# Differential attention in a two-layer decoder trunk: two small key blocks side by side in one pair of PSUM banks and one probability tile

## The edit

Before, `att_units` gave a list of units. After, `att_tiles` gives a list of tiles of one or two units. In head 0 a key block of the first half (256 queries) and one of the second half share a tile, the second at columns 256 to 511. In the other heads the diagonal unit of 384 columns and that of 128 columns share one, and the unit of 256 columns comes before them. Over the kernel 334 units become 266 tiles. Scores of a tile are issued together and have one mark, the probabilities of a tile are used together, and the banks are free after the tile's last exponential. The number of matmuls, exponentials and masks and their sizes stay as they are.

```diff
-def att_units(S, hd):
-    out = []
+def att_tiles(S, hd):
     if hd == 0:
+        lists = []
         for j in range(2):
             qs = 2 * S + j
             kbs = [kb for kb in range(2 * qs + 2) if SLOPES[0] * (256 * qs - (128 * kb + 127)) <= 130.0]
+            us = []
             for kb in kbs:
                 off = 128 if kb == 2 * qs + 1 else 0
-                out.append((kb, j * 256 + off, j * 256 + 256, kb >= 2 * qs, 2 * qs + 1 - kb, kb == kbs[0], kb == kbs[-1]))
-    else:
-        n = 4 * S + 4
-        for kb in range(n):
-            off = max(0, kb - 4 * S) * 128
-            out.append((kb, off, 512, kb >= 4 * S, 4 * S + 3 - kb, kb == 0, kb == n - 1))
-    return out
+                us.append((kb, j * 256 + off, j * 256 + 256, j * 256 + off, kb >= 2 * qs, 2 * qs + 1 - kb))
+            lists.append(us)
+        a, z = lists
+        return [([a[i]] if i < len(a) else []) + [z[i]] for i in range(len(z))]
+    n = 4 * S + 4
+    one = lambda kb, o=None: (kb, max(0, kb - 4 * S) * 128, 512, max(0, kb - 4 * S) * 128 if o is None else o, kb >= 4 * S, 4 * S + 3 - kb)
+    return [[one(kb)] for kb in range(n - 3)] + [[one(n - 2)], [one(n - 3), one(n - 1, 0)]]
...
 def pe_s(e):
-            for n, (s, hd, i, (kb, c0, c1, diag, ab, fst, fin)) in enumerate(B.units):
-                k = e.take(('sc', b, n), B.sbk, 2, freed=[('ex', b, n)])
+            for n, (s, hd, fst, fin, us) in enumerate(B.units):
+                k = e.take(('sc', b, n), B.sbk, 2, freed=[('ex', b, n, len(us) - 1)])
...
-                for c in range(2):
-                    rows = slice((hd % 2) * 64 + c * 32, (hd % 2) * 64 + c * 32 + 32)
-                    o = e.run(e.matmul(ps[:, k + c, c0:c1], kT[rows, hd // 2, kb * 128:(kb + 1) * 128], B.qT[rows, hd // 2, s * 512 + c0:s * 512 + c1]))
-                o.then_inc(*e.mark('sc', b, n))
+                for kb, c0, c1, o, diag, ab in us:
+                    for c in range(2):
+                        rows = slice((hd % 2) * 64 + c * 32, (hd % 2) * 64 + c * 32 + 32)
+                        i = e.run(e.matmul(ps[:, k + c, o:o + c1 - c0], kT[rows, hd // 2, kb * 128:(kb + 1) * 128],
+                                           B.qT[rows, hd // 2, s * 512 + c0:s * 512 + c1]))
+                i.then_inc(*e.mark('sc', b, n))
                 yield
...
 def act_s(e):
-                e.run(e.activation(B.PT[n % len(B.PT)][:, :, c0:c1], ps[:, k:k + 2, c0:c1], AF.Exp, bias=alibi(hd, ab))).then_inc(*e.mark('ex', b, n))
-                yield
+                for m, (kb, c0, c1, o, diag, ab) in enumerate(us):
+                    cols = slice(o, o + c1 - c0)
+                    e.run(e.activation(B.PT[n % len(B.PT)][:, :, cols], ps[:, k:k + 2, cols], AF.Exp, bias=alibi(hd, ab))).then_inc(*e.mark('ex', b, n, m))
+                    yield
...
 def pool_s(e):                       # one mask for each diagonal unit, as before
+                        e.wait_ge(*e.at('ex', b, n, m))
...
 def pe_pv(e):
-                e.wait_ge(*e.at('mk' if diag else 'ex', b, n))
                 pt = B.PT[n % len(B.PT)]
...
+                for m, (kb, c0, c1, o, diag, ab) in enumerate(us):
+                    e.wait_ge(*e.at('mk' if diag else 'ex', b, n, m))
...
+                    for c in range(2):
+                        for qb in range(c0 // 128, c1 // 128):
+                            p0 = o + qb * 128 - c0
+                            i = e.run(e.matmul(ps[:, k + c, qb * 65:qb * 65 + 65], pt[:, c, p0:p0 + 128], vb[:, kb, hd, 0:65],
+                                               start=fst and m == 0 and qb == 0, stop=fin and m == len(us) - 1 and qb == 3))
+                i.then_inc(*e.mark('pv', b, n))
                 yield
```

More of the change, by code:

```diff
@@ L691, in __init__ @@
                 for hd in range(4):
-                    for i, u in enumerate(att_units(2 * h + s, hd)):
-                        self.units.append((s, hd, i, u))
+                    tiles = att_tiles(2 * h + s, hd)
+                    for i, us in enumerate(tiles):
+                        self.units.append((s, hd, i == 0, i == len(tiles) - 1, us))
     blocks = [Block(b) for b in range(4)]
@@ L1810, in act_s @@
                 e.wait_ge(*e.at('sc', b, n))
-                e.run(e.activation(B.PT[n % len(B.PT)][:, :, c0:c1], ps[:, k:k + 2, c0:c1], AF.Exp, bias=alibi(hd, ab))).then_inc(*e.mark('ex', b, n))
-                yield
+                for m, (kb, c0, c1, o, diag, ab) in enumerate(us):
+                    cols = slice(o, o + c1 - c0)
+                    e.run(e.activation(B.PT[n % len(B.PT)][:, :, cols], ps[:, k:k + 2, cols], AF.Exp, bias=alibi(hd, ab))).then_inc(*e.mark('ex', b, n, m))
+                    yield
     def pool_s(e):
         for b, B in enumerate(blocks):
[L1816 to L1821, removed]
+            for n, (s, hd, fst, fin, us) in enumerate(B.units):
+                for m, (kb, c0, c1, o, diag, ab) in enumerate(us):
+                    if diag:
+                        p = B.PT[n % len(B.PT)][:, :, o:o + 128]
+                        e.wait_ge(*e.at('ex', b, n, m))
+                        e.run(e.tensor_tensor(p, p, Ub.unsqueeze(1).to_broadcast([128, 2, 128]), ALU.mult)).then_inc(*e.mark('mk', b, n, m))
+                        yield
     def pe_pv(e):
         for b, B in enumerate(blocks):
-            for n, (s, hd, i, (kb, c0, c1, diag, ab, fst, fin)) in enumerate(B.units):
-                if i == 0:
+            for n, (s, hd, fst, fin, us) in enumerate(B.units):
+                if fst:
                     k = e.take(('acc', b, s, hd), [6], 2, freed=[('oV', b, s, hd)])
@@ L1829, in pe_pv @@
                         e.wait_ge(*w)
-                e.wait_ge(*e.at('mk' if diag else 'ex', b, n))
                 pt = B.PT[n % len(B.PT)]
[L1832 to L1838, removed]
+                for m, (kb, c0, c1, o, diag, ab) in enumerate(us):
+                    e.wait_ge(*e.at('mk' if diag else 'ex', b, n, m))
+                    if kb // 8 == B.h:
+                        e.wait_ge(*(e.at('va', b, 7) if kb % 2 else e.at('vd', b, 6)))
+                    for c in range(2):
[4 more added lines that the diff above has]
+                i.then_inc(*e.mark('pv', b, n))
                 yield
@@ L1844, in dve_o @@
         for b, B in enumerate(blocks):
-            last = {(s, hd): n for n, (s, hd, i, u) in enumerate(B.units)}
+            last = {(s, hd): n for n, (s, hd, fst, fin, us) in enumerate(B.units)}
             e.wait_ge(*e.at('lam', B.li, 5))
```

## The computation

```python
def diff_attn_mixer(h, ...):            # L = 2048, 4 heads, q and k of 2 x 32, v of 64
    q = rms_norm(q.reshape(b, L, 4, 2, 32), q_norm_w); k = rms_norm(k..., k_norm_w)
    slopes = exp2(-8 * arange(1, 5) / 4)                  # 0.25, 1/16, 1/64, 1/256
    s = einsum('bqhcd,bkhcd->bhcqk', qi, k) * 32 ** -0.5  # c = 0, 1: two score maps a head
    bias = where(dist >= 0, -slopes * dist, -inf)         # dist = query position - key position
    p = softmax(s + bias)
    a = p[:, :, 0] - lam * p[:, :, 1]
    o = einsum('bhqk,bkhd->bqhd', a, v)
    ...

for i in range(2):
    h = rms_norm(x, norm1_w[i]); proj = h @ w_in[i]       # (2048, 1024) @ (1024, 2564)
    x = x + concat[gmlp(pa), mamba2_ssd(pb), pool(pc), diff_attn(pd)] @ w_out[i]
    h = rms_norm(x, norm2_w[i])
    x = x + (silu(h @ ffn_w_gate[i]) * (h @ ffn_w_up[i])) @ ffn_w_down[i]   # D_FF = 2816
```

## The kernel as it stood

| What | us |
|---|---|
| time, median of 3 (lowest, highest) | 1815.76 (1813.79, 1816.13) |
| the profiled execution: its own time | 1811.55 |
| its span on the slowest core | 1810.0 (other cores 1786.7 to 1805.3) |
| PE busy, 93% of the span | 1677.5 |
| DVE busy, 59% | 1068.3 |
| ACT busy, 45% | 813.1 |
| POOL busy, 35% | 625.9 |
| score matmuls (L1797), 668 of them | 115.5 |
| exponentials (L1811), 334 in five groups of tiles | 97.1 + 84.9 + 82.5 and two small groups |

### Its profile

How to read it: one execution, slowest core, us unless ns; L and a number is a source line. 1 busy time by engine, 2 the same in 40 slices (tenths; PEclk the granted TensorE clock), 3 DMA queues, 4 the chain that set the end, 5 groups by cost and what they waited for, 6 DMA issues and landing times.

```text
span 1810.0 us, 25444 instructions; the slowest of 8 cores (1786.7 to 1810.0 us)
## 1 busy us (share of the span) xinstructions
PE 1677.5 (93%) x10140; PEld 767.3 (42%) x10140; DVE 1068.3 (59%) x1975; ACT 813.1 (45%) x1220; POOL 625.9 (35%) x835
## 2 busy tenths in 40 slices
PE   3986987999999999799999997899999999999998
PEld 1443433444444444444444443444444444444443
DVE  3688355885643357577675556477675234565555
ACT  1666733334568745124436733333535768211110
POOL 3377844533224312144342632044432323300000
PEclk9987688999999999899999999899999999999999
DMA  9502777044192026940453426921437302954433
GB/s 156 70 1 50 166 134 93 1 71 70 25 163 36 13 73 123 175 70 1 70 88 59 88 75 97 189 47 24 65 57 136 48 1 36 198 103 72 70 47 105
DMA packets 123477, 143.29 MB, mean 79 GB/s; under 512 B 9168, under 2 KB 91616, under 8 KB 123360
## 3 DMA queue, kind: packets, MB, share of 16 engines
q0 software_dynamic: 100912, 99.07, 37.2%
q1 hardware_dynamic: 22448, 42.60, 7.5%
HBM read 223.95 MB, written 16.78 MB: 133 GB/s over the span
## 4 chain that ended last, share of the span: by engine, by line
PE 81%; DVE 6%; DMA 6%; POOL 4%; ACT 2%; issue 1%; SPq 0%; DVEq 0%; ACTq 0%; POOLq 0%
PE ps L2035 31%; PE ps L2015 15%; PE ps L1058 14%; PE ps L1935 6%; PE ps L1797 5%; PE ps L1836 4%; DMA s_wx<-w_in 3%; PE ps L1411 2%; DMA s_mix<-w_in 2%; DVE s_hT L1958 1%; DMA s_x<-w_in 1%; POOL s_mix L1029 1%; PE ps L1998 1%; DMA s_x<-xT 0%; PE ps L1567 0%
## 5 line engine op out<-in xcount | busy, mean ns | idle before, releaser
L2035 PE MATMUL ps<-s_hT,s_ring 128*128 128x512 bf16 x2816 | 672.5, 383 | 5.4 <-DVE s_x L2086 3.7
L2035 PEld LDWEIGHTS ps<-s_hT,s_ring 128*128 128x128 bf16 x2816 | 262.9, 98 | 299.7 <-issue 10.2
L2015 PE MATMUL ps<-s_act,s_ring 128*128 128x512 bf16 x1408 | 338.2, 381 | 6.1 <-DVE s_act L2076 4.8
L2086 DVE TENSOR_TENSOR s_x<-s_x,ps 128x512 f32<-128x512 f32 x384 | 254.3, 684 | 70.3 <-PE ps L2015 66.5
L2061 ACT ACTIVATE s_sg<-ps 128x512 f32<-128x512 f32 x176 | 104.7, 596 | 332.4 <-PE ps L2035 332.0
L2070 DVE SCALAR_TENSOR_TENSOR s_sg<-s_sg,ps 128x512 f32<-128x512 f32 x176 | 120.6, 686 | 223.4 <-ACT s_sg L2061 223.0
L2015 PEld LDWEIGHTS ps<-s_act,s_ring 128*128 128x128 bf16 x1408 | 128.7, 98 | 151.9 <-DVE s_act L2076 7.0
L1058 PE MATMUL ps<-s_hT,s_x 128*128 128x512 bf16 x768 | 180.5, 384 | 8.2 <-DMA s_x<-w_in 8.2
L2076 DVE SCALAR_TENSOR_TENSOR s_act<-s_sg,ps 128x512 bf16<-128x512 f32 x176 | 120.8, 686 | 76.8 <-PE ps L2035 75.5
L1797 PE MATMUL ps<-s_x,s_k 32*128 32x512 bf16 (+3 forms) x668 | 115.5, 347 | 6.6 <-ACT s_x L1811 2.2
L1811 ACT ACTIVATE s_pt<-ps,s_cF 128x1024 bf16<-128x1024 f32 (+3 forms) x109 | 97.1, 891 | 45.5 <-PE ps L1797 43.9
(11 more groups left out here) (286 smaller groups left out, 2380.6 us busy)
## 6 DMA issues: line engine op xcount, KB each, us to landing
s_ring<-ffn_w_gate POOLq DMA_DIRECT2D x20, 1024.0 KB, 13.9
s_ring<-ffn_w_up POOLq DMA_DIRECT2D x20, 1024.0 KB, 10.3
s_ring<-ffn_w_down POOLq DMA_DIRECT2D x20, 1024.0 KB, 9.1
s_x<-w_in POOLq DMA_DIRECT2D x12, 1024.0 KB, 20.1
s_x<-xT SPq DMA_DIRECT2D x8, 1024.0 KB, 15.6
xspill<-s_x SPq DMA_DIRECT2D x8, 1024.0 KB, 13.9
s_x<-xspill SPq DMA_DIRECT2D x8, 1024.0 KB, 11.4
out<-s_x SPq DMA_DIRECT2D x32, 256.0 KB, 3.6
```

The source lines that it names most:

```text
L2015: i = e.run(e.matmul(ps[:, k, :], wd[:, jb, c * 128:(c + 1) * 128], actr[:, a % NACT, :], start=(jb == 0), stop=(jb == n - 1)))
L2035: i = e.run(e.matmul(ps[:, k, :], wt[:, c, jb * 128:(jb + 1) * 128], hT[:, S // 2, s, c, :], start=c == 0, stop=c == 7))
L2086: e.run(e.tensor_tensor(x, x, ps[:, e.bank('dn', f, g, S, c), :], ALU.add)).then_inc(*e.mark('xa', f, g, S, c))
```

## Timing with the edit

The edit saved 1.1% of the run time.

The changed kernel takes 1794.09 us (median of 4 runs), the kernel before 1815.95 us (median of its 4 runs by then); the ratio is 0.9888, with a 95% interval of 0.9868 to 0.9908, or 20 us less. On another chip, later, the ratio was 0.9903 (0.9883 to 0.9924).

A forecast was written before the change was run, and what follows sets the result against it. The prediction took TensorE's own work as the limit in the later blocks and, in block 0, a chain without FFN filler; 1815.8 - 7 - 1 was rounded to 1809 us, with a range of 1797 to 1820 us.

The forecast's parts named there:

- The sum: Whole kernel: 1815.8 us less 7 for the later blocks and 1 for block 0, rounded to 1809 us.
- Which limit holds: Later blocks' attention: FFN matmuls fill every gap, TensorE is busy 118.4 of 120 us and its own work sets the time.
- The price of a join: Each turn costs about 0.10 us; a join saves one or both, so 54 later joins give 5 to 11 us, taken as 7.
- The deduction for second masks: Later blocks: 7 us taken from 5 to 11, some lost where joined tiles wait for second masks, 0.24 us per wait.
- Block 0: First block, no FFN filler: 14 joins slightly shorten the chain of exponential, mask and value matmuls, perhaps 1 us, no more.
- the other side: Joined tiles wait for both exponentials and masks, 0.1 to 0.2 us per join beyond savings: 1822 us; slower by over 0.2%: 0.16.
- The scatter of the order: Everything around the change: the new static order adds a scatter of a few microseconds of its own.

## Review

### Why the prediction was wrong

**The measured outcome and its cause.** The kernel became 1.1% faster, 1815.95 to 1794.09 us; forecast were 1809 us and a range of 1797 to 1820. The largest cause is the one named in the forecast, at more than its size: 68 times less, TensorE makes a visit to the 32-row scores between 128-row matmuls, and each visit costs two turns, one in and one out. On one chip the kernels before, changed, and changed with one 128-row matmul between the two units of every joined tile (every engine's order otherwise kept) ran together. The changed one had gained 18 us, and the added matmuls took 11 us of them back (ratio 0.9963 instead of 0.9903), 1.8 us of which are their own columns. With a 32-row matmul at the same places, which makes no turn, the kernel took 11 to 12 us less than with the 128-row one. So the turns are worth 9 to 12 us. The rest, 7 to 9 us of the 18, comes with the new static order and the tiles that now hold two units; the runs do not part these two. By the mean of the eight cores in place of the slowest the gain was 14 us and this rest only 2 to 4.

**The sum.** It went 1815.8 - 7 - 1, which is 1807.8; the forecast wrote 1809 us for it and gave the new order no term of its own.

**Which limit holds.** The forecast said that in the later blocks TensorE is full and its own work sets the time. Right: from 560 to 680 us it is busy 116 of 120 us after the change, and the turns taken out there came out of the total.

**The price of a join.** The forecast read about 0.10 us for the way in and 0.10 us for the way out, which the runs bore out: a joined tile takes 0.56 us with a 128-row matmul between its halves, 0.35 us with a 32-row one. The first step that failed is what it made of them. It granted a join "one or both" of the two, 0.1 to 0.2 us, and booked 7 us for 54 joins, 0.13 each. A join always saves both, since a visit less is one way in and one way out less. The traces show 10.9 us less of turns in the later blocks, 0.20 us a join, the top of the forecast's 5 to 11. The Trainium skill, "TensorEngine Tiling (Array Packing)", Key Properties, says that a change of tiling mode drains TensorE while going from tile to tile in one mode does not; the trace agrees, with 0.21 us between the two runs with an added matmul.

**The deduction for second masks.** The forecast took 7 and not 11 us because some was to be lost where the value matmuls of a joined tile wait for its second mask. This was wrong: in the later blocks the value matmuls waited 1.4 us for masks before and 0.5 us after (mean of the eight cores).

**Block 0.** It was to give 1 us and took 7.6 us: its turns fell by 5.0 us, its waits rose by 9.5 us. In one stretch at 184 to 192 us masks stood in a row on GpSimd, the previous head's norm queued behind them, VectorE's order put the release of the accumulator behind that norm's reduction, and TensorE waited 4.37 us. The forecast named block 0 as the place that joined tiles hit hardest, but only in its sentence for the other side. That the joins themselves are the cause of all 9.5 us is not shown: with the new sequence of units and nothing joined, block 0 has 5.8 us more waits too.

**The scatter of the order.** This is the other step that failed, and at the slowest core the larger miss: "a few microseconds", with nothing in the sum, stood for 7 to 9 us, while the forecast's 8 us for all joins stood for 9 to 12. Together with the turns it pushed the time out of the range. Every edit of the units makes the scheduler draw a new order for all engines. With the new sequence and nothing joined the kernel took 0.9924 of the time before (0.9892 to 0.9957); with blocks 1 to 3 joined and block 0 as before, 1.0005 (0.9964 to 1.0045), although its turns are 10.1 us less. What differs are waits, at hand-overs above all; TensorE's waits are 123 to 138 us in all. The changed kernel's own order is no better than the old one in the sum of its waits: block 0 has 9.5 us more, block 3 has 12.7 us less. What fell are the waits for the weights of the first projections (w_in) at the hand-overs to blocks 2 and 3; in block 2 other waits took their place. In the mean of the eight cores they were 14.6 us before and 5.3 us after, in the traces of the one chip. Before, they took from 4.7 to 23.9 us, and the four cores that waited over 20 us were the four slowest, so the slowest core gained more than the mean. In the order with nothing joined they are 0. Why the weights come late in one order and not in another stays open.

**The other side.** Slower, to 1822 us, needed joined tiles to cost more in waits than their turns save. All waits together rose by 0.7 us, against 15.8 us less of turns.

### What to carry to other kernels

Count how often TensorE changes between 32-row and 128-row matmuls and price each visit at both of its turns (here 0.21 us, as much as the 512 columns of the visit themselves); put neighbouring small units into one visit. Where a scheduler draws the whole order from a model, one edit moves waits everywhere by as much as the edit's own gain (here by 0.4 to 0.8 per cent), so keep the order fixed to measure the edit, and try the neighbouring orders before judging the idea. Look at all cores and not at one: the mean of the cores told the turns' share clearly, while the slowest core mixed in waits for weights that differ from core to core. Blocks with nothing to fill in want their own check: here masks bunched in block 0, and the gain of its turns was lost in waits.

### What the runs showed of the hardware

An extra 32-row matmul of 64 columns between scores adds 0.03 us to a joined tile of 0.32 us, an extra 128-row one 0.24 us. In block 1, at a granted clock of 1.00, the turns cost the same 0.10 us in and 0.11 us out whether the visit has 512 or 256 columns.

Masks on GpSimd that start while VectorE runs on two operands in SBUF took longer. In the timeline of the kernel before, with VectorE idle, three masks in a row start 0.62 to 0.63 us apart:

```profile
203.99 0.67 POOL L1820 TENSOR_TENSOR s_act<-s_act,s_cB 128x256 bf16<-128x256 bf16 x1
204.62 0.67 POOL L1820 TENSOR_TENSOR s_pt<-s_pt,s_cB 128x256 bf16<-128x256 bf16 x1
205.24 0.67 POOL L1820 TENSOR_TENSOR s_wx<-s_wx,s_cB 128x256 bf16<-128x256 bf16 x1
```

In the changed kernel a mask that starts while VectorE adds two operands in s_ring takes 1.13 us:

```profile
180.79 1.13 DVE L1345 TENSOR_TENSOR s_ring<-s_ring 128x525 f32<-128x525 f32 x1
...
181.32 1.13 POOL L1828 TENSOR_TENSOR s_pt<-s_pt,s_cB 128x256 bf16<-128x256 bf16 x1
...
182.41 0.66 POOL L1828 TENSOR_TENSOR s_wx<-s_wx,s_cB 128x256 bf16<-128x256 bf16 x1
```

The next mask takes 0.66 us although VectorE's following instruction of that kind starts 0.10 us after it. Of the 128 masks of each core five start inside an instruction of this line or of L1367, which has two operands in SBUF too, and take 1.11 to 1.14 us each; the others take 0.67 us in the median. VectorE's instruction of 525 columns takes 1.13 us in the lines shown; those of this line with 520 to 529 columns that no work on GpSimd overlaps take 0.69 to 0.71 us. The Trainium skill, "SBUF — State Buffer", Who interferes with whom, says that a VectorE instruction with two SBUF inputs contends with a GpSimd instruction that reads SBUF; these lines agree, and no run here isolates it.
